# Memory cross-attention of the prompt with joined weights: the query weights with the memory keys, the output weights with the memory values

### What is the reference?

```python
def memory_attend(h, mem_k, mem_v, w_q, w_o):
    Bn, T = h.shape[:2]
    q = (h @ w_q).reshape(Bn, T, MEM_HEADS, MEM_HEAD_DIM)
    s = jnp.einsum('bqhd,bkhd->bhqk', q, mem_k).astype(jnp.float32) * MEM_SCALE
    p = jax.nn.softmax(s, axis=-1).astype(mem_v.dtype)
    o = jnp.einsum('bhqk,bkhd->bqhd', p, mem_v).reshape(Bn, T, MEM_HEADS * MEM_HEAD_DIM)
    return o @ w_o
...
    x = x + (jax.nn.sigmoid(a_conv) * y_a + jax.nn.sigmoid(a_mla) * y_b) @ w_mix_out
    # memory cross-attention
    x = x + memory_attend(rms_norm(x, g_mem_q), mem_k, mem_v, w_qm, w_om)
    # squared-ReLU MLP
    hm = rms_norm(x, g_mlp)
    x = x + jnp.square(jax.nn.relu(hm @ w_up)) @ w_down
```

### Which lines change?

For a head, the scores are `(h @ Wq) @ K^T`, and the output is `(P @ V) @ Wo`. The new kernel computes `Wq @ K^T` and `V @ Wo` of the prompt's memory in tile 0 (from new input `w_qmt`, the transpose of `w_qm`), holds them in the two `HID` buffers for that tile, and writes them to the places from which tiles 1 to 7 load the panels `qm` and `om`. A prompt tile then goes from `h` straight to scores, exponentials, their sums (`msum`) and the division, and from there to `update('om')`. The sample rows keep the four-step form. They need the plain weights, so tile 7 loads four more panels (`qo`, `ow`), which are converted from f32 by GpSimd DMAs. Some bubbles change, and the estimate of the dense work per tile (`whole`) goes from 1200 to 1168 matmuls.

```diff
@@ -276,8 +276,25 @@
             return w_up[0:1024, 512 * i:512 * i + 512]
         if m == 'dn':
             return w_down[1024 * (i // 2):1024 * (i // 2) + 1024, 512 * (i % 2):512 * (i % 2) + 512]
-        src = dict(mx=w_mix_out, qm=w_qm, om=w_om)[m]
+        src = dict(mx=w_mix_out, qt=w_qmt, qo=w_qm, ow=w_om)[m]
         return src[0:1024, 512 * i:512 * i + 512]
+
+    def panels_of(t):
+        out = []
+        for n in tile_panels:
+            if n == ('mx', 0) and t == 0:
+                out += [('qt', 0), ('qt', 1)]
+            if n[0] == 'qm' and t == 0:
+                continue
+            if n[0] == 'om' and t == 0:
+                out.append(('ow', n[1]))
+                continue
+            out.append(n)
+            if t == 7 and n == ('qm', 1):
+                out += [('qo', 0), ('qo', 1)]
+            if t == 7 and n == ('om', 1):
+                out += [('ow', 0), ('ow', 1)]
+        return out
 
     early = [n for n in tile_panels if n[0] == 'dn']
     pan_dst = {}
@@ -1009,7 +1026,9 @@
             mset('dve', ones[:], 1.0, ['ones'])
             mset('dve', halo[:], 0.0, ['halo_p'])
 
-            all_panels = [n for _ in range(8) for n in tile_panels]
+            all_panels = [n for t in range(8) for n in panels_of(t)]
+            first = len(panels_of(0))
+            direct = ('qt', 'qo', 'ow')
             pn = dict(load=0, use=0, pos=0)
             loaded = {}
             live = set()
@@ -1033,7 +1052,7 @@
                     cells = [('wr', u) for u in us]
                     flat = WRT[:, p, :] if w == 1 else WRT[:, p:p + 2, :].rearrange("p u x -> p (u x)")
                     view = flat.rearrange("p (kc c) -> p kc c", kc=8)
-                    if k < len(tile_panels) and n not in early:
+                    if n[0] in direct or (k < first and n not in early):
                         dma('pool', view, pan_src(n).rearrange("(kc p) c -> p kc c", p=128), [], cells)
                     else:
                         dma('sp', flat, pan_dst[n], [('wsc', n)], cells)
@@ -1048,7 +1067,7 @@
                     pump()
                 pn['use'] += 1
                 view, cells_, us, flat = loaded.pop(k)
-                if k < len(tile_panels) and n not in early:
+                if k < first and n not in early and n[0] not in direct:
                     dma('sp', pan_dst[n], flat, cells_, [('wsc', n)])
                 return view, cells_, us
 
@@ -1284,7 +1303,8 @@
                             cp('pool', pt['halo'][:, j, :], vj[:, N:N + 2], [vjc], [pt['hc']])
                             yield cost(pt)
                             psg, c_g = yield from group(pt, pgb, jj, A['nT'], nc_)
-                            tt('dve', A['wT'][:, j, 0:N], ct[:, 0:N], psg[:, 0:N], ALU.mult, [ctc, c_g], [('wT', k)])
+                            tt('dve', A['wT'][:, j, 0:N], ct[:, 0:N], psg[:, 0:N], ALU.mult, [ctc, c_g],
+                               [('wT', k)] + ([('wTm', j)] if k == 'p' else []))
                             yield cost(pt)
                     drop(pu, pgc, pgb)
                 for pt in parts:
@@ -1315,21 +1335,57 @@
                 yield ('odone', t)
                 if t + 1 < 8:
                     load_nT(t + 1)
-                yield ('bubble', 2.0)
+                if t == 0:
+                    for i in range(2):
+                        pq = take(('qt', i))
+                        for m in range(4):
+                            for j in range(2):
+                                ps, pc = CR.get()
+                                for hh in range(2):
+                                    for dc in range(2):
+                                        c = 4 * j + 2 * hh + dc
+                                        mms(ps[:, hh * 256:(hh + 1) * 256], pq[0][:, c, m * 128:(m + 1) * 128],
+                                            memKTp[:, c, :], dc == 0, dc == 1, ['memKTp'] + pq[1], [pc])
+                                cp(('act', 'dve')[j], HID[j][:, 4 * i + m, :], ps[:, :], [pc], [('hid', 'p', j, 4 * i + m)])
+                                yield 2 * MMC
+                        drop(pq)
+                    for s in range(2):
+                        ps, pc = CR.get()
+                        pb = ps[:, :].bitcast(BF16)
+                        for c in range(8):
+                            tr(pb[:, c * 128:(c + 1) * 128], memVp[:, s, c * 128:(c + 1) * 128], ident[:, :],
+                               ['memVp', 'ident'], [pc])
+                        cp('act', memKTp[:, :, s * 128:(s + 1) * 128], pb.rearrange("p (c t) -> p c t", c=8), [pc],
+                           ['memKTp'])
+                        yield 0.45
+                    for j in range(2):
+                        dma('sp', pan_dst[('qm', j)].rearrange("p (c x) -> p c x", c=8), HID[j],
+                            [('hid', 'p', j, c) for c in range(8)], [('wsc', ('qm', j))])
+                else:
+                    yield ('bubble', 2.0)
+
+                def home(nm, i):
+                    if t == 0 and nm in ('qm', 'om'):
+                        return (HID[i], [('hid', 'p', i, c) for c in range(8)], [])
+                    return take((nm, i))
 
                 def update(nm, srcnm, half_scale, gidx):
-                    pans = [take((nm, 0)), take((nm, 1))]
+                    pans = [home(nm, 0), home(nm, 1)]
                     rows = [(pt, s) for pt in parts for s in range(pt['nsub'])]
                     wait_a = wait_x = wait_b = None
                     for n, (pt, s) in enumerate(rows):
                         np_ = pt['np']; k = pt['k']; X = pt['X']; src = pt['A'][srcnm]
                         xc = ('X', k, s)
+                        if nm == 'om' and k == 's':
+                            drop(*pans)
+                            pans = [take(('ow', 0)), take(('ow', 1))]
                         for hf in range(2):
                             ps, pc = CR.hold()
                             v, wc, _ = pans[hf]
                             for kc in range(8):
+                                sc1 = ('mTm', kc) if nm == 'om' and k == 'p' else (srcnm, k)
                                 mm(ps[0:np_, :], src[:, kc, s * 128:s * 128 + np_], v[:, kc, :], kc == 0, kc == 7,
-                                   [(srcnm, k)] + wc, [pc])
+                                   [sc1] + wc, [pc])
                                 if kc == 3:
                                     yield 4 * MMC
                                     if wait_a is not None:
@@ -1399,27 +1455,76 @@
                     return n0
 
                 prev = yield from update('mx', 'mT', 0.5, 1)
+                p0 = parts[0]
+                wTp = p0['A']['wT']; mTp = p0['A']['mT']
+
+                def msum(hm):
+                    pss, pcs = CR.get()
+                    for kt in range(2):
+                        mm(pss[:, :], ones[:, :], wTp[:, 2 * hm + kt, :], kt == 0, kt == 1,
+                           ['ones', ('wTm', 2 * hm + kt)], [pcs])
+                    rcb, rcc = TR.get()
+                    act(rcb[:, :], pss[:, :], AF.Ln, [pcs], [rcc])
+                    act(rcb[:, :], rcb[:, :], AF.Exp, [rcc], [rcc], scale=-1.0)
+                    for kt in range(2):
+                        c = 2 * hm + kt
+                        tt('dve', mTp[:, c, :], wTp[:, c, :], rcb[:, :], ALU.mult, [('wTm', c), rcc],
+                           [('mTm', c), ('mT', 'p')])
+
+                due = []
                 for half in range(2):
-                    pq = take(('qm', half))
+                    pq = home('qm', half)
 
                     def qm_use(pt, jj, ps, pc):
-                        N = pt['N']
-                        cp('act', pt['A']['wT'][:, half * 4 + jj, 0:N], ps[:, 0:N], [pc], [('wT', pt['k'])])
+                        c = half * 4 + jj
+                        act(wTp[:, c, :], ps[:, :], AF.Exp, [pc], [('wTm', c)], scale=MEM_SCALE)
+                        if c % 2:
+                            due.append(c // 2)
                     n0 = 0
                     if half == 0:
                         n0 = yield from after_norm(prev, 1, pq, qm_use)
-                    for jj in range(4):
-                        for pt in parts:
-                            if pt['k'] == 'p' and jj < n0:
-                                continue
+                    for jj in range(n0, 4):
+                        ps, pc = yield from group(p0, pq, jj, p0['A']['hT'], cells(p0, 'hT'))
+                        ready, due[:] = list(due), []
+                        qm_use(p0, jj, ps, pc)
+                        yield cost(p0)
+                        for hm in ready:
+                            msum(hm)
+                            yield 2 * MMC
+                    drop(pq)
+                if t == 0:
+                    yield ('bubble', 0.6)
+                for hm in due:
+                    if t:
+                        yield ('bubble', 0.9)
+                    msum(hm)
```

(40 more changed lines are left out.)

### What did one profiled run look like?

One profiled execution on the slowest core, in us unless ns is written; L12 is line 12 of the kernel. 1 busy time (PEld: TensorE's weight loads), 2 busy tenths in 40 slices (PEclk: granted clock), 3 DMA queues, 4 the chain that ended last, 5 costly groups with the idle time before them and its releaser, 6 DMA issues.

```text
span 3663.5 us, 75830 instructions; the slowest of 8 cores (3638.3 to 3663.5 us)
## 1 busy us (share of the span) xinstructions
PE 3335.4 (91%) x24871; PEld 1726.8 (47%) x24871; DVE 1127.5 (31%) x1896; ACT 1996.3 (54%) x4103; POOL 549.6 (15%) x743
## 2 busy tenths in 40 slices
PE   4789858999889999989999999999999999998898
PEld 2455424455445444545454545454445454544443
DVE  3555422121142313232332223222322232234322
ACT  3566535787655645565556555655565556531321
POOL 1211211202101021102110201021102110211021
PEclk8999979999999999999999999999999999999999
DMA  8877899977664345544544554444653453352322
GB/s 179 189 194 177 196 194 225 211 167 170 170 197 141 122 155 188 148 141 138 173 149 134 158 166 151 135 131 163 180 152 127 154 163 127 125 170 100 114 98 90
DMA packets 317174, 573.59 MB, mean 157 GB/s; under 512 B 65148, under 2 KB 234036, under 8 KB 290044
## 3 DMA queue, kind: packets, MB, share of 16 engines
q1 hardware_dynamic: 139740, 417.22, 35.1%
q10 hardware_dynamic: 114912, 103.10, 11.7%
q0 software_dynamic: 62144, 48.43, 10.1%
HBM read 516.80 MB, written 108.18 MB: 171 GB/s over the span
## 4 chain that ended last, share of the span: by engine, by line
PE 70%; ACT 4%; DMA 4%; DVE 4%; issue 3%; ACTq 1%; DVEq 0%; SPq 0%; POOL 0%; POOLq 0%
PE psC L312 51%; PE psS L312 11%; PE psAcc L315 6%; ACT junkC L325 1%; PE psC L315 1%; ACT PT L323 1%; PE psC L319 1%; DMA wr<-w_mla_out 1%; DMA wr<-w_mix_out 1%; DMA wr<-w_in 1%; DVE hT_p L329 1%; DVE G L329 1%; ACT tmpf L323 1%; DMA osc<-ost 1%; DVE tmpf L335 1%
## 5 line engine op out<-in xcount | busy, mean ns | idle before, releaser
L323 ACT ACTIVATE PT<-psS 128x512 bf16<-128x512 f32 (+3 forms) x2304 | 1228.9, 563 | 750.0 <-PE psAcc L315 595.7
L315 PEld LDWEIGHTS psAcc<-Vb,PT 128*128 128x128 bf16 x8288 | 531.1, 98 | 425.8 <-issue 16.3
L312 PE MATMUL psC<-nT_p,wr 128*128 128x512 bf16 x2560 | 655.0, 385 | 27.4 <-DMA wr<-w_in 18.9
L315 PE MATMUL psAcc<-Vb,PT 128*128 128x65 bf16 x8288 | 613.9, 194 | 4.6 <-ACT PT L323 2.9
L312 PE MATMUL psC<-hT_p,wr 128*128 128x512 bf16 x2336 | 580.7, 381 | 8.9 <-DVE hT_p L329 3.4
L312 PE MATMUL psC<-wr,G 128*128 128x512 bf16 x2048 | 509.8, 381 | 0.5 <-DVE G L329 0.5
L329 POOL TENSOR_TENSOR G<-tmpf 128x512 bf16<-128x512 f32 x256 | 265.6, 1039 | 1272.6 <-ACT tmpf L323 1083.8
L312 PE MATMUL psS<-Qb,Kb 100*128 100x512 bf16 (+1 forms) x1120 | 398.5, 366 | 34.5 <-ACT PT L323 31.2
L312 PE MATMUL psS<-G,Kb 100*128 100x512 bf16 (+1 forms) x1120 | 403.3, 370 | 28.4 <-ACT PT L323 13.5
L329 DVE TENSOR_TENSOR G<-psC,G 128x512 f32<-128x512 f32 x320 | 221.1, 691 | 668.3 <-PE psC L312 609.7
L323 ACT ACTIVATE tmpf<-psC 128x512 f32<-128x512 f32 (+1 forms) x468 | 258.0, 559 | 290.3 <-PE psC L312 234.9
(11 more groups left out here) (203 smaller groups left out, 3005.1 us busy)
## 6 DMA issues: line engine op xcount, KB each, us to landing
wr<-wsf SPq DMA_DIRECT2D x162, 1024.0 KB, 4.9
wr<-wsh SPq DMA_DIRECT2D x196, 512.0 KB, 4.6
xt<-x_p SPq DMA_DIRECT2D x32, 512.0 KB, 12.2
G<-x_p SPq DMA_DIRECT2D x32, 512.0 KB, 8.1
y_p<-G SPq DMA_DIRECT2D x32, 512.0 KB, 5.0
wsh<-wr SPq DMA_DIRECT2D x28, 512.0 KB, 8.9
wsf<-wr SPq DMA_DIRECT2D x14, 1024.0 KB, 11.6
wr<-w_in POOLq DMA_DIRECT2D x20, 512.0 KB, 26.8
```

Of the source, the lines that this page charges most:

```text
L312: P.emit('pe', lambda e: e.matmul(out, lhsT=lhsT, rhs=rhs, start=start, stop=stop), reads, writes)
L315: P.emit('pe', lambda e: e.matmul(out, lhsT=lhsT, rhs=rhs, start=start, stop=stop, skip_group_check=True), reads, writes)
L323: P.emit('act', lambda e: e.activation(out=out, in_=in_, func=func, bias=bias, scale=scale), reads, writes)
```

### How fast was the old version?

| | before |
| --- | --- |
| median of 3 runs | 3694.81 us (3687.1 to 3872.21) |
| time of the profiled execution | 3665.05 us |
| its span on the slowest core | 3663.5 us |
| TensorE matmuls busy | 3335.4 us (91%), 24871 instructions |
| ScalarE busy | 1996.3 us (54%) |
| VectorE busy | 1127.5 us (31%) |
| GpSimd busy | 549.6 us (15%) |
| chain that ended last, share of TensorE | 70% |
| HBM | 171 GB/s over the span |

### Did it help?

The edit saved 1.7% of the run time.

| | before | after |
| --- | --- | --- |
| median of 5 runs each | 3694.81 us | 3624.39 us (3617.53 to 3637.92) |
| ratio of the undisturbed runs | | 0.9831, 95% interval 0.9806 to 0.9855 |
| span of the slowest core, profiled execution | 3663.5 us (core 2) | 3627.4 us (core 6) |
| median span of cores 0 to 3 | 3658.0 us | 3594.2 us |

The kernel became faster by 62 us by the ratio (0.0169 of 3694.81; its interval is 54 to 72 us) and by 70 us by the medians. In some executions the cores of one die run at a lower clock; the ratio leaves those out and counts the profiled execution of before (3665.05 us), the medians do neither, which is why the two differ. The forecast was 3657 us, with a range down to 3635 us: the kernel gained more than the range allowed.

The account below looks back on a forecast made before the run. The prediction took TensorE to bound the stretches where the change acts. It summed -40.5 us of TensorE work, -5 of waits, +6 in tile 7 and +2 in tile 0 to -37.5 us: 3657 us, between 3635 and 3682.

Parts of the forecast that it names:

- Direction and kind: Whole kernel: faster, 3657 us, by less than 2%; chance of staying within 2% 0.94, of over 2% faster 0.04.
- 0.216 us each, all on the path: Prompt's separate score and value matmuls: dropping 128 and 128 of 512 columns saves 55.3 us at the dense pace.
- The waits that go away, put at 5 us: TensorE waits before score (11.1 us) and value matmuls (1.5 us): 5 us counted as gained, the remaining chain mostly covered.
- ScalarE has room: Attention steps are only moved, and ScalarE can take them, since it loses the 64 copies of the query.
- New waits of 6 us in tile 7: Memory stage of tile 7: four more converted panels and a ring of four full panels cause some 6 us waiting.
- The 33 us that the forecast called tile 7's memory stage: Tile 7 before the change: its memory stage was read as 33 us with TensorE busy 25.36.
- The join at 14.8 us and 2 us of transfers: Tile 0, computing the combined weights: added matmuls and transposes cost 14.8 us, panel loads on saturated DMA some 2 us.
- The stated way to a slower kernel: Tile 7: four converting loads serialise, each waiting some 25 us uncovered, giving about 3750 us; over 2% slower 0.02.

### Why was the prediction right in kind and too small in size?

The main cause: in tiles 1 to 6 the prompt's separate score and value groups stood in a stretch whose pace ScalarE set (busy for 92 to 96% of it in five of the six tiles; in tile 2 71%), and the change ended that stretch as a whole. In tile 3 it lasted 17.80 us with ScalarE busy for 17.10 and TensorE for 16.10. It held 40 matmuls of the memory attention, 8.6 us at 0.216 us each, and about 20 attention steps that had been put there to fill waits. After, the 8 memory exponentials run beside the long score groups, with 11 attention exponentials, and ScalarE is 76% busy. Tiles 1 to 6 became 63.1 us shorter (71.2 us less in the memory stages, 8.1 us more in the rest, which took over 31 of the attention steps). Of this 41.5 us are the 192 removed matmuls at 0.216 us, so 21.6 us came on top of them.

Point by point:

- **Direction and kind: right.** Fewer TensorE instructions made the kernel faster, by less than 2%: ratio 0.9831 (0.9806 to 0.9855), about 62 us, where 37.5 us were forecast. The time of 3624.39 us lies below the range, which ended at 3635 us.
- **"0.216 us each, all on the path": right in the sum, wrong as the mechanism.** The pace was read in a dense stretch of tile 7 and applied to groups in a stretch of another kind. With half of those matmuls left out and the groups kept, the kernel before gained nothing (ratio 0.9998, 0.9975 to 1.0020); with twice as many it lost 25 us where 55 us were due. The gain does not come from single matmuls but from ending the stretch: its ScalarE work, its groups and its matmuls together. That 55.3 us served well as a term of the sum is in part luck. With 252 matmuls put back into long groups of the new kernel, it became 59 us slower (54 us by their pace).
- **The waits that go away, put at 5 us: the step that failed.** The forecast had TensorE's idle time before the two kinds of group, 11.1 and 1.5 us, and took most of it for covered or unavoidable. Measured were 21.6 us beyond the matmuls' price in tiles 1 to 6: there TensorE's idle time fell by 13.0 us, and its busy time by 8.5 us more than 41.5 (some 2 us of this are 4 attention steps). Two other runs bear it out. With the matmuls put back in long groups, tiles 1 to 6 were still 24 us shorter than before. Without the join the changed kernel had 16 us there beyond the price. What set the pace was ScalarE: in tile 3's stretch, half the matmuls left out gained 0.6 us, 8 added ScalarE exponentials cost 4.1 us, and 8 ScalarE instructions fewer (VectorE did a scaling in their place, without the division) gained 2.0 us, whereupon TensorE was busy for 15.69 of 15.78 us. Over the memory stages of tiles 1 to 6 the added instructions cost 21.9 us (the kernel 31 us), and the removed ones gave 12.0 us; the kernel's time fell by 6 us then, with an interval that holds zero. So relieving ScalarE alone, with every matmul kept, is shown to give about 12 us in those tiles. How the rest of the 21.6 us divides between the waits of the chain and the broken-up groups was not tried.
- **"ScalarE has room": wrong.** It was an average: 54% over the span, 96% in the stretch of tile 3 that the change removes. The forecast's own row of tile 0 had ScalarE busy for 26.53 of 31.00 us beside TensorE's 27.98. The Trainium skill, page "Perfetto Trace Analysis", section "Optimization Strategy", says that the most contended engine can change from one regime of a kernel to the next. This trace agrees: it was TensorE in the dense stretches (77.92 of 78 us) and ScalarE in the score and value stretch.
- **New waits of 6 us in tile 7: did not come.** The sample's groups waited for no transfer; the plain query panels landed 11.1 us after issue instead of 24.5 us, in a stage where the DMA engines were 60% busy. Tile 7 and the end became 10.0 us shorter, more than their 6.9 us of matmuls: in its memory stage TensorE's idle time fell from 14.4 to 9.9 us on core 1. ScalarE did not set the pace there (66% busy in the score and value stretch, which holds no attention steps in tile 7), so this part is most likely waits of the chain that went away; no run separates it. The 33 us that the forecast called tile 7's memory stage are the query projection, scores and values; the whole stage took 90 us.
- **The join at 14.8 us and 2 us of transfers: the matmuls right, the transfers too small.** Tile 0 became 15.1 us longer although it lost 6.9 us of matmuls, so the join cost 22 us there; against a changed kernel without the join tile 0 was also 22 us longer. Over the whole second phase the join cost 18 us, and 11 us in the timed runs, whose intervals overlap. TensorE waited 14.5 us for the mixing panels behind the two new ones on core 1, 9.9 us more than before. The granted clock of that stage was 0.94, against 0.97 before and 1.00 without the join, so a part of the 22 us is lower clock; the two were not separated.
- **The stated way to a slower kernel**, the four converting loads one behind the other in tile 7 at some 25 us each, did not occur: they landed 11.1 and 11.2 us after issue, and no matmul waited for them.

By place, the forecast of -37.5 us was +9.9 us in tile 0, -46.5 us in tiles 1 to 6 and -0.9 us in tile 7. The traces show +15.1, -63.1 and -10.0 us, and -2.6 us ahead of the second phase, where nothing was changed: -60.5 us. The timed runs gave 62 us less, with an interval of 54 to 72.

### What carries over to other kernels?

Before a removed instruction is priced at its engine's pace, read which engine is full in the stretch where it stands, not over the whole span: an engine at 54% of the span can be at 96% in the 18 us that matter. Where another engine set the pace, as here, removing half of the matmuls gained nothing, and removing the whole stretch gained more than its matmuls. A filler loads every engine that it uses. With no attention steps the same stretch took 14.4 us in tile 7, and ScalarE was busy for 66% of it; with about 20 of them it took 17.8 us in tile 3, and ScalarE was full. The filler still paid, since 20 steps ran for 3.4 us, but what was left to gain there had become ScalarE's. That moving the steps away would end this is argued from the two tiles and was not run.

### What did the runs show of the hardware that was not expected?

- TensorE's busy time can read 90% (16.10 of 17.80 us) in a stretch from which 16 of its 512-column matmuls can be taken with a gain of only 0.6 us, while ScalarE was busy for 17.10 us of it; TensorE's busy time fell by 2.85 us, less than the 3.5 us of their pace.
- A converting load of 1 MB into SBUF landed 11.1 or 11.2 us after issue in tile 7, against 18.3 to 33.9 us for loads of the same kind in tile 0 of the two kernels, where the DMA share of the neighbouring window was 1.01.
- An exponential of 512 bf16 columns from SBUF to SBUF took 657 ns in the full stretch, where one that reads f32 from PSUM took 624 ns; each added instruction lengthened the memory stages by 0.46 us.
